# The mixer's convolution accumulates in PSUM, and the rows of the final scaling are copied to SBUF first

## The edit

The two slots of `conv` move from SBUF to PSUM: slot j is now the first 528 columns of `pair_ps[j]`, banks 4 and 5 for one and 6 and 7 for the other. Slot 0 lies over `PRE_ROWS` and slot 1 over `FINAL_ROWS`, so ScalarE copies `FINAL_ROWS` to an SBUF tile `final_rows` after its copy of block 1, and VectorE's second convolution waits for that copy; the scaling of `xT` reads the SBUF tile. The order also changes. On VectorE the memsets of `prev`, `dt_t` and the padding of two `xbc` blocks go ahead of the wait for the norm's rows, the scaling of blocks 0 and 1 and the first convolution go ahead of the wait for `dt_l` and the end of `dt`, and the other blocks' padding is set after them. On ScalarE the copies of blocks 2 and 3 both come ahead of the first two SiLUs.

```diff
--- before.py
+++ after.py
@@ -290,8 +290,8 @@
 
         ssd_odd = mixer + sum(size(shape) for _, shape in ssd_plan)
         xst_odd, xdt_odd = plan(("xst_odd", [P, XC, P]), ("xdt_odd", [P, D]), start=ssd_odd)
-        conv, dtm, ysb, mix_sq = plan(
-            ("conv", [P, 2, T2]), ("dtm", [P, 3, T2]), ("ysb", [P, KC, T2]), ("mix_sq", [P, 3, T2]), start=ssd_odd)
+        dtm, ysb, mix_sq = plan(("dtm", [P, 3, T2]), ("ysb", [P, KC, T2]), ("mix_sq", [P, 3, T2]),
+                                start=ssd_odd + size([P, 2, T2]))
 
         mix_n, = plan(("mix_n", [P, 40]), start=ssd_odd + 4 * size([P, T2]))
         assert size([P, XC, P]) + size([P, D]) <= size([P, 2, T2]) + size([P, 3, T2])
@@ -419,6 +419,10 @@
 
         PRE_ROWS = pair_ps[0][:, PAD:TP]
         FINAL_ROWS = bank(7)
+        final_rows = mix_sq[:, 1, 0:S]
+
+        def conv(j):
+            return pair_ps[j][:, 0:T2]
 
         def rstd_rows(name, c0, n):
             base = NORMS[name][2]
@@ -1184,10 +1188,12 @@
                 if k == XBC_RAW:
                     xbc_raw(0)
             xbc_raw(1)
+            act.wait_ge(s["final_rows"], 1)
+            nc.scalar.copy(final_rows, FINAL_ROWS).then_inc(s["final_rows"], 1)
 
             def conv_silu(b, j):
                 act.wait_ge(s["conv_in"], b + 1)
-                nc.scalar.activation(xbc[:, bass.ds(b, 1), PAD:TP], conv[:, j:j + 1, :], ACT.Silu)\
+                nc.scalar.activation(xbc[:, bass.ds(b, 1), PAD:TP], conv(j).unsqueeze(1), ACT.Silu)\
                   .then_inc(s["conv_done"], 1)
 
             g0, b0 = SLAB0["xbc"], BLOCK0["xbc"]
@@ -1198,7 +1204,7 @@
 
                     act.wait_ge(s["slab_done"], g0 + j + 1 + 2 * i)
                     act.wait_ge(s["conv_done"], 4 * i + 2 * j - 3)
-                    nc.scalar.activation(two(conv[:, j, :]), halves(gemm_ps[(b0 + j) % 2]), ACT.Identity,
+                    nc.scalar.activation(two(conv(j)), halves(gemm_ps[(b0 + j) % 2]), ACT.Identity,
                                          scale=cols[:, 1, bass.ds(2 * i + (j + XC * 3), 1)],
                                          bias=cols[:, 1, bass.ds(2 * i + (j + VEC_B["conv_b"]), 1)])\
                       .then_inc(s["conv_done"], 1)
@@ -1215,6 +1221,7 @@
             nc.scalar.preload_act_table_set("silu_and_others")
             for j in range(2):
                 xbc_raw(2 + j)
+            for j in range(2):
                 conv_silu(j, j)
             with act.Fori(2, XC // 2) as i:
                 xbc_pair(i)
@@ -1885,6 +1892,9 @@
             steps.wait()
             nc.vector.tensor_tensor(pre_r[:, 5:9], pre_r[:, 5:9], pre_r[:, 0:4], ALU.mult).then_inc(s["pre_scales"], 1)
 
+            steps(nc.vector.memset(xbc[:, 0:2, 0:PAD], 0.0))
+            steps(nc.vector.memset(dt_t[:, :], 0.0))
+            steps(nc.vector.memset(prev[:, :], 0.0))
             dve.wait_ge(s["pre_rows"], 1)
             nc.vector.tensor_tensor(meta_n[:, :, :], meta_g[:, :, :],
                                     PRE_ROWS[:, 0:META].unsqueeze(1).to_broadcast([P, KC, META]), ALU.mult)\
@@ -1919,18 +1929,11 @@
             steps.wait()
             nc.vector.tensor_tensor(dtm[0:16, 1, :], dtm[0:16, 0, :], dtm[0:16, 2, :], ALU.add)\
               .then_inc(s["dt_e"], 1)
-            dve.wait_ge(s["dt_l"], 1)
-            steps(nc.vector.scalar_tensor_tensor(dtr, dtm[0:16, 0, :], 0.0, dtm[0:16, 1, :], ALU.max, ALU.add))
-            steps(nc.vector.tensor_scalar(neg_a[:, :], neg_a[:, :], -1.0, None, ALU.mult))
-            steps.wait()
             b0 = BLOCK0["xbc"]
             for n in range(XBC_EARLY):
                 dve.wait_ge(s_evac[(b0 + n) % 2], 2 + (b0 + n) // 2)
                 steps(nc.vector.tensor_tensor(xbc[:, n, PAD:TP], xbc[:, n, PAD:TP], PRE_ROWS, ALU.mult))
-            steps(nc.vector.memset(xbc[:, :, 0:PAD], 0.0))
-            steps(nc.vector.memset(dt_t[:, :], 0.0))
             steps.wait()
-            dve.sem_inc(s["dt_ready"], 1)
 
             taps = 4
 
@@ -1944,7 +1947,7 @@
                     if i:
                         dve.wait_ge(s["conv_done"], 3 + j)
                         dve.wait_ge(s_evac[(b0 + j) % 2], 2 + (b0 + j) // 2 + i)
-                    steps(nc.vector.tensor_scalar(conv[:, j:j + 1, :], xk[:, :, PAD:TP], w_col(taps - 1),
+                    steps(nc.vector.tensor_scalar(conv(j).unsqueeze(1), xk[:, :, PAD:TP], w_col(taps - 1),
                                                   cols[:, 1, bass.ds(2 * i + (j + VEC_B["conv_b"]), 1)], ALU.mult, ALU.add))
                     steps.wait()
                 else:
@@ -1954,24 +1957,29 @@
                 for k in range(1, taps):
                     if k > 1:
                         steps.wait()
-                    o = conv[:, j:j + 1, k:T2]
+                    o = conv(j)[:, k:T2].unsqueeze(1)
                     ins = nc.vector.scalar_tensor_tensor(o, xk[:, :, PAD:TP - k], w_col(taps - 1 - k), o, ALU.mult, ALU.add)
                     if k < taps - 1:
                         steps(ins)
                     else:
                         ins.then_inc(s["conv_in"], 1)
 
-            for j in range(2):
-                convolve(0, j)
-            steps(nc.vector.memset(prev[:, :], 0.0))
-            dve.wait_ge(s["final_rows"], 1)
+            convolve(0, 0)
+            dve.wait_ge(s["dt_l"], 1)
+            steps(nc.vector.scalar_tensor_tensor(dtr, dtm[0:16, 0, :], 0.0, dtm[0:16, 1, :], ALU.max, ALU.add))
+            steps(nc.vector.tensor_scalar(neg_a[:, :], neg_a[:, :], -1.0, None, ALU.mult))
+            steps(nc.vector.memset(xbc[:, 2:XC + 1, 0:PAD], 0.0))
+            steps.wait()
+            dve.sem_inc(s["dt_ready"], 1)
+            dve.wait_ge(s["final_rows"], 2)
+            convolve(0, 1)
 
             def conv_pair(i):
                 for j in range(2):
                     convolve(i, j)
                     x_k = xT[:, bass.ds(2 * i + (j - 2), 1), META:T2]
                     steps(nc.vector.scalar_tensor_tensor(x_k, x_k, cols[:, 0, bass.ds(2 * i + (j - 2 + COL["final_g"]), 1)],
-                                                         FINAL_ROWS.unsqueeze(1), ALU.mult, ALU.mult))
+                                                         final_rows.unsqueeze(1), ALU.mult, ALU.mult))
 
             conv_pair(1)
             with dve.Fori(2, 1 + KC // 2) as i:
```

## The computation

```python
    return rms_norm(x, final_g)                  # end of the first block
...
def causal_dwconv(x, w, b):
    K = w.shape[0]
    L = x.shape[1]
    xp = jnp.pad(x, ((0, 0), (K - 1, 0), (0, 0)))
    y = b
    for k in range(K):
        y = y + xp[:, k:k + L] * w[k]
    return y

def ssd_mixer(z, xbc, dt_raw, conv_w, conv_b, dt_bias, a_log, d_skip, norm_g):
...
    xbc = jax.nn.silu(causal_dwconv(xbc, conv_w, conv_b)).astype(f32)
    xs = xbc[..., :SSD_INNER].reshape(Bsz, L, H, P)
    Bm = xbc[..., SSD_INNER:SSD_INNER + G * N].reshape(Bsz, L, G, N)
    Cm = xbc[..., SSD_INNER + G * N:].reshape(Bsz, L, G, N)
    dt = jax.nn.softplus(dt_raw.astype(f32) + dt_bias.astype(f32))
    A = -jnp.exp(a_log.astype(f32))
...
def second_block(...):
...
        xn = rms_norm_2(h, mix_pre_g[l])
        proj = xn @ w_in[l]
        z = proj[..., OFF_Z:OFF_XBC]
        xbc = proj[..., OFF_XBC:OFF_DT]
        dt_raw = proj[..., OFF_DT:OFF_Q]
...
        y_ssd = ssd_mixer(z, xbc, dt_raw, ssd_conv_w[l], ssd_conv_b[l], ssd_dt_bias[l],
                          ssd_a_log[l], ssd_d[l], ssd_norm_g[l])
```

## The kernel as it stood

| | before |
|---|---|
| median of 3 runs | 1638.16 us (1637.65 to 1638.55) |
| profiled execution | 1641.85 us, span 1640.1 us |
| PE busy | 1560.5 us (95%), 10718 matmuls |
| DVE busy | 1035.7 us (63%) |
| ACT busy | 514.1 us (31%) |
| POOL busy | 900.1 us (55%) |
| chain that ended last | PE 82%, DVE 10%, ACT 4% |

### One profiled run, no edit

How to read it: one execution, slowest core, us unless ns; L and a number is a source line. 1 busy time by engine, 2 the same in 40 slices (tenths; PEclk the granted TensorE clock), 3 DMA queues, 4 the chain that set the end, 5 groups by cost and what they waited for, 6 DMA issues and landing times.

```text
span 1640.1 us, 29113 instructions
## 1 busy us (share of the span) xinstructions
PE 1560.5 (95%) x10718; PEld 1359.1 (83%) x10718; DVE 1035.7 (63%) x1591; ACT 514.1 (31%) x1099; POOL 900.1 (55%) x838
## 2 busy tenths in 40 slices
PE   6999999999999999999988999999998999999997
PEld 4888877897878888999987878888997989898885
DVE  4499846469738867886768887774335665654001
ACT  3311012131146763334345555554214101111101
POOL 1455531566783408764428743443572777777774
PEclk8999999999999999999999999999999999999998
DMA  9347421223210003222111111121230333333332
GB/s 317 114 122 210 150 71 53 89 78 90 78 39 2 28 1 90 78 78 65 41 38 52 46 47 52 38 59 46 72 95 22 96 90 90 94 97 100 94 90 89
DMA packets 208568, 131.08 MB, mean 80 GB/s; under 512 B 5294, under 2 KB 194254, under 8 KB 208350
## 3 DMA queue, kind: packets, MB, share of 16 engines
q1 hardware_dynamic: 208478, 129.82, 26.6%
HBM read 127.71 MB, written 2.10 MB: 79 GB/s over the span
## 4 chain that ended last, share of the span: by engine, by line
PE 82%; DVE 10%; ACT 4%; issue 2%; DMA 1%; SPq 0%; DVEq 0%; ACTq 0%
PE ps L2293 22%; PE ps L2294 21%; PE ps L2296 21%; PE ps L2619 2%; DVE sb_sum L2119 2%; PE ps L2643 2%; PE ps L2940 1%; DMA ada_first<-in_ada_w 1%; PE ps L2848 1%; PE ps L2916 1%; PE ps L2606 1%; PE ps L2597 1%; PE ps L2504 1%; DVE op_lo L1510 1%; PE ps L2433 1%
## 5 line engine op out<-in xcount | busy, mean ns | idle before, releaser
L754 POOL TENSOR_SCALAR w_hi<-raw 128x512 fp32r<-128x512 f32 x370 | 278.8, 754 | 637.4 <-PE ps L2296 240.2
L756 POOL TENSOR_TENSOR w_lo<-raw,w_hi 128x512 fp32r<-128x512 f32 x370 | 527.4, 1425 | 30.9
L2293 PE MATMUL ps<-xn_hi,w_hi 128*128 128x264 f32 (+1 forms) x800 | 235.0, 314 | 12.9 <-ACT xbc L1205 4.7
L2293 PE MATMUL ps<-op_hi,w_hi 128*128 128x512 f32 x608 | 215.7, 355 | 1.8 <-DVE op_lo L1510 1.7
L2294 PE MATMUL ps<-xn_lo,w_hi 128*128 128x264 f32 (+1 forms) x800 | 213.5, 287 | 0.0
L2294 PE MATMUL ps<-op_lo,w_hi 128*128 128x512 f32 x608 | 205.0, 354 | 0.0
L2296 PE MATMUL ps<-op_hi,w_lo 128*128 128x512 f32 x608 | 178.0, 353 | 0.0
L2293 PEld LDWEIGHTS ps<-xn_hi,w_hi 128*128 128x128 f32 x800 | 152.8, 191 | 26.8 <-issue 13.5
L2293 PE MATMUL ps<-u_hi,w_hi 128*128 128x258 f32 (+1 forms) x528 | 163.0, 322 | 2.1 <-DVE u_lo L2180 1.8
L2296 PE MATMUL ps<-xn_hi,w_lo 128*128 128x264 f32 (+1 forms) x800 | 164.0, 287 | 0.0
L2294 PE MATMUL ps<-u_lo,w_hi 128*128 128x258 f32 (+1 forms) x528 | 162.7, 322 | 0.0
(11 more groups left out here) (449 smaller groups left out, 3161.6 us busy)
## 6 DMA issues: line engine op xcount, KB each, us to landing
raw<-in_w_in SPq DMA_DIRECT2D x45, 512.0 KB, 3.9
raw<-in_w_up SPq DMA_DIRECT2D x44, 512.0 KB, 3.8
ada_ring<-in_ada_w SPq DMA_DIRECT2D x14, 1024.0 KB, 5.2
raw<-in_w_in_ab SPq DMA_DIRECT2D x20, 512.0 KB, 5.7
raw<-in_w_in_c SPq DMA_DIRECT2D x20, 512.0 KB, 3.8
ada_first<-in_ada_w SPq DMA_DIRECT2D x4, 2048.0 KB, 16.4
raw<-in_w_out SPq DMA_DIRECT2D x16, 512.0 KB, 3.6
raw<-in_w_down SPq DMA_DIRECT2D x16, 512.0 KB, 3.6
```

What stands on the lines that cost most here:

```text
L754: steps(nc.gpsimd.tensor_scalar(hi, r, 1.0, 0.0, ALU.mult, ALU.add))
L756: nc.gpsimd.tensor_tensor(lo, r, hi.bitcast(F32), ALU.subtract)\
L2293: mm(o[:, 512 * b:512 * b + n], w_h[:, k, :], hi[:, k0 + k, c0:c0 + n], start=a, stop=False)
```

## Measured

About level: a run takes 0.45% less time than it did.

| | before | after |
|---|---|---|
| median, timed side by side | 1638.37 us | 1632.17 us |
| profiled execution | 1641.85 us, span 1640.1 us | 1631.75 us, span 1630.0 us |
| PE busy | 1560.5 us | 1554.9 us |
| DVE busy | 1035.7 us (63%) | 1025.2 us (63%) |
| POOL busy | 900.1 us (55%) | 893.4 us (55%) |

The ratio after to before is 0.9955, with a 95% interval of 0.9941 to 0.9968: 6.2 us by the medians, 7.4 us by the ratio, whose interval reaches from 5.2 to 9.7 us.

A forecast was written before the change was run, and what follows sets the result against it. TensorE was taken to bound the stage, at about 5.85 us a slab. Stops 1.4 + 3.1 and clock 1.8 make 6.3 us, with 0.4 more 6.7 us: 1631.5 us, between 1628.5 and 1635.5.

The forecast's parts named there:

- The stops and the clock: TensorE in the xbc slabs: its stops of 1.4 and 3.1 us go, with about 1.8 us of clock loss behind them.
- The price of a tap in PSUM: VectorE's convolutions: a tap costs about 0.8 us in PSUM, against 1.2 us for one shape in SBUF.
- VectorE's schedule: First convolution ends near 685 us instead of 691.8, second near 691 instead of 696; block 4 leaves its accumulator near 696.
- the 2 us of memsets: On VectorE: some 2 us of memsets leave the start of the convolutions.
- ScalarE's order: Block 3's copy goes ahead of the SiLUs; TensorE's 1.4 us wait was for that copy, behind the first SiLU.
- The 0.4 us behind the last convolution: End of the stage: 0.4 us more gained from the shorter last convolution and the table load behind it.
- The dearer scaling of `xT`: On VectorE: the scaling becomes all-SBUF and some 0.3 us dearer, where VectorE then has slack.
- The way to the other side: Taps in PSUM cost 1.5 us or more, VectorE falls behind TensorE in every block, about 1645 us; slower 0.03.

## Looking back

### Why the prediction was right, and where it was not

**The main cause.** TensorE bounds the stage of the `xbc` slabs, at about 5.85 us a slab. It had two stops there, 1.4 and 3.1 us, because VectorE's first convolutions were late and ScalarE frees an accumulator only behind the SiLU of an earlier block. Here are TensorE's first matmuls behind the two stops in the kernel before, and then ScalarE's SiLUs (L1190), late by their waits for VectorE, with the copies (L1177 and L1205) that free the accumulators behind them:

```profile
693.02 0.39 PE L2293 MATMUL ps<-xn_hi,w_hi 128*128 128x264 f32 x1 [1.40 <-ACT xbc L1177]
...
702.23 0.39 PE L2293 MATMUL ps<-xn_hi,w_hi 128*128 128x264 f32 x1 [3.11 <-ACT xbc L1205]
```

```profile
691.83 0.64 ACT L1190 ACTIVATE xbc<-conv 128x528 f32<-128x528 f32 x1 [8.04 <-DVE conv L1958]
692.38 0.58 ACT L1177 COPY xbc<-ps 128x528 f32<-128x528 f32 x1
...
700.06 0.64 ACT L1190 ACTIVATE xbc<-conv 128x528 f32 x1 [3.34 <-DVE conv L1958]
...
701.59 0.59 ACT L1205 COPY xbc<-ps 128x528 f32 x1
```

Behind the longer stop the clock fell for some 5 us (0.69 and 0.63 of full speed granted), worth about 2.2 us. The change removed both stops and the fall of the clock: 30 us of the stage hold 249 matmuls instead of 195, 54 x 0.12 = 6.5 us, and the stage is 6.7 us shorter, 66.5 instead of 73.2. An extra delay of 5.8 us on VectorE in the changed kernel, with nothing else altered, brought back a stop of 4.1 us, a fall of the clock, a stage of 73.2 us and a time 0.13% above the kernel before. The predicted sum was 6.7 us and the time 1631.5; measured were 1632.17, and 6.2 us by the medians or 7.4 by the ratio (5.2 to 9.7). That the predicted 6.7 us are those of the stage to the tenth is luck: the loss of clock was 0.4 us larger than forecast, and 0.4 us forecast behind the last convolution did not come.

**The stops and the clock: right.** The prediction added the two stops (4.5 us) and the clock loss behind them (1.8 us, from 33 matmuls missing in 15 us less the idle time). The traces give 4.5 and, as the rest of the 6.7 us, 2.2. The fall came behind the stop of 3.1 us alone; around the stop of 1.4 us the granted clock was 1.00.

**The price of a tap in PSUM: right.** It was taken at 0.8 us from the same operation with one PSUM input, 0.74 us; the taps took 0.77 us, with hardly any spread. In SBUF the taps took 0.76 to 1.83 us in the same place. What disturbed them is GpSimd, as far as the timelines show. Of the 22 taps in SBUF that the timeline lists apart, the seven that began while GpSimd was idle took 0.76 or 0.77 us, and the 15 that began inside one of its instructions took 0.88 to 1.83. In PSUM they took 0.76 to 0.77 in either case. Here are VectorE's first tap with bias (L1947) and the first three taps of the kernel before from the chain of waits, and then GpSimd's (POOL) work beside them from the timeline:

```profile
686.63 1.64 DVE conv L1947
...
688.29 1.00 DVE conv L1958
...
689.32 1.69 DVE conv L1958
...
691.04 0.77 DVE conv L1958
```

```profile
686.67 1.30 POOL L756 TENSOR_TENSOR w_lo<-raw,w_hi 128x512 fp32r<-128x512 f32 x1
687.93 0.80 POOL L754 TENSOR_SCALAR w_hi<-raw 128x512 fp32r<-128x512 f32 x1
688.82 1.62 POOL L756 TENSOR_TENSOR w_lo<-raw,w_hi 128x512 fp32r<-128x512 f32 x1
691.81 0.94 POOL L754 TENSOR_SCALAR w_hi<-raw 128x512 fp32r<-128x512 f32 x1 [1.37 <-issue]
```

The tap that starts at 689.32 ends at 691.01, 0.57 us after GpSimd's instruction (688.82 to 690.44) has ended; the tap at 691.04 has GpSimd idle beside it and takes 0.77. The Trainium skill, page "SBUF — State Buffer", section "SBUF: two separate sides", says that a VectorE instruction with two SBUF inputs and a GpSimd instruction that reads SBUF exclude each other from a shared port pair for a whole instruction. By that rule the tap at 689.32 did its work only behind GpSimd's instruction, for which 0.57 us are somewhat short of 0.77, but GpSimd's times are rough in the profile. Otherwise it agrees with the rows of the taps, with the 0.77 us of every tap that has one input in PSUM, and with GpSimd's `w_lo`, often 1.62 us beside taps in SBUF and mostly 1.29 us beside taps in PSUM; the two long ones there, 1.80 and 1.60 us, ran beside the scaling of `xT`, whose operands now all lie in SBUF.

**VectorE's schedule: right.** Counted from the start of the stage the first convolution was forecast to end at 685 us, the second at 691, and block 4 to leave at 696. The changed kernel's execution came to the stage 2.1 us earlier; with these added they came at 685.0, 690.3 and 695.7. Not all of the 2 us of memsets left the start of the convolutions: 1.08 us of padding came back between the first and the second.

**ScalarE's order: not needed.** The prediction named block 3's copy ahead of the SiLUs as what the change does about the stop of 1.4 us. With that order alone undone in the changed kernel the ratio was 0.9961 against 0.9955, and no stop came back: the first SiLU is over by the time that block 3's slab is done. With the accumulator in PSUM and both orders as before that stop was gone as well. So VectorE's earliness is enough for it. Whether ScalarE's order alone would also have been enough, with VectorE as late as before, no run shows.

**The 0.4 us behind the last convolution: wrong.** It was forecast from the shorter last convolution and the earlier table load. The last convolution did take 2.39 us instead of 3.83, but ScalarE then waited 1.32 us for TensorE's `z` slab, and the distance between the traces is 8.7 us at the last `xbc` slab and 8.7 at the first `dt_k`. It was gained on an engine that was not the last to arrive.

**The dearer scaling of `xT`: too high.** Forecast at 0.3 us more, it was 0.035 us in the main group: 771 ns with all operands in SBUF against 736 with one in PSUM. It cost nothing, as VectorE was idle there for 2.6 us a block.

**The way to the other side did not happen.** It needed taps of 1.5 us or more in PSUM; they took 0.77.

**Do the two halves add?** No. The new order with the accumulator left in SBUF took 0.9989 of the time before, the accumulator in PSUM with the old order 0.9975, both together 0.9955. In the stage that is 0.7, 2.8 and 6.7 us. Each half alone still lets one stop stand (3.1 and 2.0 us) with a fall of the clock behind it (about 2.9 and 1.8 us). With the order alone the first stop goes, but TensorE only comes 1.6 us earlier to the second, which stays at 3.1 us.

### What to carry to other kernels

When TensorE waits in a chain of two alternating accumulators, follow the engine that frees them back to the engine that is late: with VectorE early, moving the freeing copy added nothing. Count missing matmuls against a full stretch (here 249 in 30 us) to price a stop with the clock loss behind it. Two fixes of one late chain need not add: here each alone left a stop, and most of the gain came when the last one was gone. A VectorE accumulator that lies in SBUF beside a busy GpSimd can cost more than its length says; with one input in PSUM it kept its 0.77 us.

### What the hardware showed beyond the expected

- In this stage the four stops of 2.0 to 4.1 us were each followed by a fall of the clock within the next microseconds, costing 1.7 to 2.9 us of matmuls. The stops of 1.6 us ahead of `z` and of 1.4 us for block 3 had a granted clock of 1.00 in the 10 us around them.
- The loss depends on the execution, not only on the stop: a stop of 3.1 us cost about 2.1 us of clock in one trace (granted 0.69 and 0.63) and 2.9 in another (0.50 and 0.50).
- With VectorE's accumulator in PSUM GpSimd was faster too: its two-input subtraction `w_lo` has a mean of 1457 ns in the stage before and 1324 after.
